# TensorE's walk over sixteen experts: straight code replaced by a loop of four experts a pass

### Which function is being tuned?

```python
def hier_moe(h, wr_g, br_g, wr_e, br_e, w_gate, w_up, w_down):
    ...
    y = jnp.zeros_like(h)
    for e in range(N_EXPERTS):
        hid = jax.nn.silu(h @ w_gate[e]) * (h @ w_up[e])
        y = y + (hid @ w_down[e]) * combine[:, e:e + 1].astype(h.dtype)
    return y
```

### What does the change do?

TensorE's code for the sixteen experts stood out in full, one copy for each expert, with sixteen register loads of block numbers ahead of it. Now a loop of three passes holds four experts, and a fifth, straight copy of four follows for the last ones. Each expert loads three registers of its own (more, first, end) from counts_i when its turn comes. The inner loop counts from 0 to more and adds first to each number. The waits for weights are worked out from the loop's register. The transposes of block 0 come right after the wait for the router. The matmuls, their order and the other engines are as before.

```diff
--- before.py
+++ after.py
@@ -531,13 +531,8 @@
 
 
             slots, _ = slot_before[("exp", l)]
-            v = v % 4
             u = 3 * (v % 2)
             return slots[u], slots[u + 1], slots[u + 2] if v < 2 else SLOTS + v - 2
-
-        def expert_fill(e, j):
-
-            return e // 4 + 1 if j == 2 else e // 2 + 1
 
         def expert_weights(s, k):
             whole = ring[:, s, :] if s < SLOTS else spare_slots[s - SLOTS]
@@ -909,6 +904,7 @@
                     last = [k for k in made if place[k][0] == b][-1]
                     emptied(pe, last)
                 pe.wait_ge(routed[l], 1)
+                turn_rows(0)
                 def first_half(g, v):
 
                     wg, wu = [expert_weights(s, 8) for s in expert_slots(l, v)[:2]]
@@ -922,40 +918,48 @@
                     mm.then_inc(gu_full[l], 1)
                     turn_rows(g + 1)
 
-                def down_before(g, e):
+                def down_before(g, v):
 
                     pe.wait_ge(hidt_ready[l], g)
-                    down(expert_weights(expert_slots(l, e)[2], 4))
-
-                def weights_landed(e, j):
-
-                    s = expert_slots(l, e)[j]
-                    pe.wait_ge(slot_in[s], 16 * (filled[s] + expert_fill(e, j)))
-
-
-                ends = [pe.value_load(counts_i[0:1, 2 * N_EXP + e:2 * N_EXP + e + 1], min_val=2, max_val=MAX_BLOCKS)
-                        for e in range(N_EXP)]
-                turn_rows(0)
+                    down(expert_weights(expert_slots(l, v)[2], 4))
+
+                def weights_landed(four, v):
+
+                    slots = expert_slots(l, v)
+                    for s in slots[:2]:
+                        pe.wait_ge(slot_in[s], 32 * four + 16 * (filled[s] + v // 2 + 1))
+
+                def expert(four, v, last):
+
+                    more = pe.value_load(counts_i[0:1, bass.ds(4 * four + v, 1)], min_val=1, max_val=N_TOK // BLOCK)
+                    first = pe.value_load(counts_i[0:1, bass.ds(4 * four + (N_EXP + v), 1)], min_val=0,
+                                          max_val=MAX_BLOCKS)
+                    end = pe.value_load(counts_i[0:1, bass.ds(4 * four + (2 * N_EXP + v), 1)], min_val=1,
+                                        max_val=MAX_BLOCKS)
+                    s = expert_slots(l, v)[2]
+                    pe.wait_ge(slot_in[s], 16 * four + 16 * (filled[s] + 1))
+                    pe.sem_inc(pe_steps, 1)
+
+                    with pe.Fori(0, more) as i:
+                        first_half(first + i + 1, v)
+                        down_before(first + i + 1, v)
+                        turn_hidden(first + i + 1)
+                    if not last:
+                        weights_landed(four + (v + 1) // 4, (v + 1) % 4)
+                        first_half(end, (v + 1) % 4)
+                    down_before(end, v)
+                    if not last:
+                        turn_hidden(end)
+
                 weights_landed(0, 0)
-                weights_landed(0, 1)
                 first_half(0, 0)
                 pe.sem_inc(y_full[l], 1)
                 turn_hidden(0)
-                for e in range(N_EXP):
-                    weights_landed(e, 2)
-                    pe.sem_inc(pe_steps, 1)
-
-                    with pe.Fori(ends[e - 1] + 1 if e else 1, ends[e]) as g:
-                        first_half(g, e)
-                        down_before(g, e)
-                        turn_hidden(g)
-                    if e + 1 < N_EXP:
-                        weights_landed(e + 1, 0)
-                        weights_landed(e + 1, 1)
-                        first_half(ends[e], e + 1)
-                    down_before(ends[e], e)
-                    if e + 1 < N_EXP:
-                        turn_hidden(ends[e])
+                with pe.Fori(0, N_EXP // 4 - 1) as four:
+                    for v in range(4):
+                        expert(four, v, False)
+                for v in range(4):
+                    expert(N_EXP // 4 - 1, v, v == 3)
                 n_all = pe.value_load(counts_i[0:1, 3 * N_EXP:3 * N_EXP + 1], min_val=1, max_val=MAX_BLOCKS)
                 pe.wait_ge(y_ready[l], n_all + 1)
                 pe.wait_ge(hgt_ready[l], n_all + 1)
```

### What did one profiled run look like?

The page is one execution under the profiler, slowest core; times in us unless marked ns, Lnnn a source line. Parts: engine busy times, 40 slices in busy tenths (PEclk is TensorE's granted clock), DMA queues, the critical chain, the costliest instruction groups (busy, mean ns, idle before and its releaser), DMA issues.

```text
span 1388.5 us, 27911 instructions
## 1 busy us (share of the span) xinstructions
PE 1088.1 (78%) x11122; PEld 705.1 (51%) x11122; DVE 505.5 (36%) x945; ACT 350.0 (25%) x750; POOL 102.6 (7%) x96
## 2 busy tenths in 40 slices
PE   2688878987896398999998158899983888988880
PEld 0466665544444254555555147796643545454440
DVE  0661313675344133223232584016723322222123
ACT  1431203554421021112121331306721112111111
POOL 2100000000100200000000332410001000000001
PEclk9899989999997599999999567899996899899895
DMA  9813567997645589998997352129007799999942
GB/s 293 278 50 108 225 229 229 293 259 300 208 189 212 202 323 345 394 372 332 387 351 276 124 160 91 46 81 322 7 3 273 263 390 385 391 385 389 385 168 103
DMA packets 89290, 340.86 MB, mean 245 GB/s; under 512 B 13723, under 2 KB 50665, under 8 KB 66663
## 3 DMA queue, kind: packets, MB, share of 16 engines
q1 hardware_dynamic: 61094, 292.70, 56.9%
q0 software_dynamic: 9568, 25.94, 6.1%
q10 hardware_dynamic: 18528, 20.73, 4.7%
HBM read 313.22 MB, written 26.13 MB: 244 GB/s over the span
## 4 chain that ended last, share of the span: by engine, by line
PE 44%; DMA 32%; DVE 10%; issue 4%; ACT 4%; ACTq 3%; POOL 1%; SPq 1%; DVEq 0%; POOLq 0%
PE bank L919 11%; DMA ring<-in_w_up_dram 11%; DMA ring<-in_w_mod_dram 10%; PE bank L783 8%; DMA big<-hbuf 8%; PE bank L872 6%; PE bank L781 5%; PE bank L903 4%; ACTq L1254 2%; PE bank L754 2%; PE bank L861 2%; PE bank L885 1%; PE bank L736 1%; PE bank L822 1%; PE bank L1017 1%
## 5 line engine op out<-in xcount | busy, mean ns | idle before, releaser
L919 PE MATMUL bank<-ring,big 128*32 128x256 f32 x4736 | 298.6, 408 | 36.4 <-DMA ring<-in_w_up_dram 34.4
L919 PEld LDWEIGHTS bank<-ring,big 128*32 128x32 f32 x4736 | 159.0, 117 | 147.7 <-issue 68.7
L783 PE MATMUL bank<-ring_parts,h_t_parts 128*128 128x384 f32 (+3 forms) x512 | 150.7, 374 | 27.3 <-DVE ring_parts L551 18.1
L1743 DVE TENSOR_TENSOR big<-big,bank 64x256 f32<-64x256 f32 x74 | 31.3, 423 | 269.4 <-ACT big L1243 269.4
L783 PEld LDWEIGHTS bank<-ring_parts,h_t_parts 128*128 128x128 f32 x512 | 101.3, 207 | 41.5 <-issue 28.6
L1733 DVE COPY big<-big 32x1024 f32 (+1 forms) x78 | 85.5, 1096 | 79.5 <-issue 35.7
L1243 ACT ACT_TABLE_LOAD x37 | 47.5, 1283 | 214.9 <-issue 198.0
L754 PE MATMUL bank<-cst,h_tok 128*128 128x128 f32 x368 | 58.1, 305 | 48.3 <-DVE h_tok L1292 39.8
L783 PE MATMUL bank<-ring_parts 128*128 128x384 f32 (+3 forms) x256 | 95.2, 372 | 0.0
L885 PE MATMUL bank<-cst,big 32*128 32x32 f32 x608 | 52.0, 226 | 49.2 <-DVE big L1733 49.1
L1243 ACT ACTIVATE big<-bank 64x256 f32<-64x256 f32 x74 | 27.9, 377 | 236.8 <-PE bank L919 185.3
(11 more groups left out here) (196 smaller groups left out, 1284.4 us busy)
## 6 DMA issues: line engine op xcount, KB each, us to landing
ring<-in_w_gate_dram SPq DMA_DIRECT2D x32, 2048.0 KB, 13.2
ring<-in_w_up_dram SPq DMA_DIRECT2D x32, 2048.0 KB, 18.7
ring<-in_w_mod_dram SPq DMA_DIRECT2D x24, 2048.0 KB, 15.0
ring<-in_w_down_dram SPq DMA_DIRECT2D x16, 2048.0 KB, 16.0
h_t<-in_w_down_dram SPq DMA_DIRECT2D x8, 2048.0 KB, 14.0
h_tok<-in_w_down_dram SPq DMA_DIRECT2D x8, 2048.0 KB, 11.7
big<-hbuf ACTq DMA_DIRECT2D x82, 128.0 KB, 10.3
hbuf<-big ACTq DMA_DIRECT2D x304, 32.0 KB, 7.6
```

The lines of the kernel that those rows point to most:

```text
L783: mm = pe.matmul(dst[:, lo:n], h[:, k, i * P:(i + 1) * P], w[:, k, lo:n], **flags)
L919: mm = pe.matmul(gu[32 * j:32 * j + 32, 0:256], hgt[:, k, :], w[:, k, 256 * (j % 2):256 * (j % 2) + 256], start=(k == 0), stop=(k == KD - ...
```

### How fast was the old version?

| | before |
|---|---|
| median of 3 runs | 1390.33 us (1386.43 to 1393.2) |
| the profiled execution | 1390.33 us, its span 1388.5 us, granted clock 0.894 |
| TensorE busy (matmul) | 1088.1 us, 78% |
| gate and up products, L919 and L903 down products | 298.6 and 67.7 us |
| queue q1 (weights) | 292.70 MB, 56.9% of 16 engines |
| queue q8 (instructions) | 82 packets, 1.34 MB, 0.4% |
| experts, layer 0 | about 474 to 771 us |
| experts, layer 1 | about 1082 to 1352 us |

### What happened to the run time?

Slower: a run takes 3.4% more time than it did.

The changed kernel takes 1437.09 us (median of 4 runs, 1433.58 to 1438.84), against 1389.07 us for the kernel before on the same chip: 1.034 times as long, 95% interval 1.0306 to 1.0373. It is 48 us slower.

A forecast was written before the change was run, and what follows sets the result against it. The prediction took nearly full transfers to bound both expert stages, with TensorE close behind. Loads added 7 us, jumps back 2 us and earlier block 0 transposes nothing: 9 us more, so 1399 us, range 1385 to 1419 us.

The forecast's parts named there:

- register loads: Between hidden transposes and next gate product: 0.9 us an expert, 29 us over both layers, 12 us on the chain, taken as 7.
- jumps back: TensorE's loop over four experts, two jumps in each layer: about 1 us each, half counting, adding 2 us.
- much dearer: Slower case in both expert stages: a jump or load costing far more than estimated would give 1420 us.
- The price of a load: TensorE's register loads at each expert: estimated 0.3 us a load; the wait for first rows only bounds it at 1.1 us.
- What of this counts: Both expert stages: some 40% of 29 us falls on the chain, 12 us, cut to 7 as full transfer queues absorb part.
- That transfers bound the stage and TensorE stands close behind: Both expert stages: DMA engines busy 0.95 to 0.96 of the time; TensorE does a block every 6.44 us without gaps that matter.
- The rival, that shorter code streams fewer instructions,: Expert stages: transfers absorb all added cost and fewer instructions shorten the weights' queue, about 1383 us; no separate chance given.

### Why was the prediction wrong?

The forecast was 9 us more, 7 for register loads and 2 for jumps back; the measured time is 48.0 us more. The main cause is the jump back over a body of four experts, taken four times. TensorE's sequencer spent 5.86 to 6.84 us in each of these branches, and with loads moved ahead the time rose from 1389.17 us without such a jump to 1403.17 us with one a layer and 1420.90 us with two, 31.7 us for four. The rest is the register loads at the borders: in straight code, three at each expert's turn cost 17 us (1401.48 against 1384.49 us). Together that is 31.7 + 17.0 = 48.7 us. Each of the two terms is known to some 9 us only, so it is partly luck that their sum meets the measured 48.0 us so closely; that both are there is clear of noise. Point by point:

- **The jumps back, forecast at about 1 us each of which half counts, 2 us in all: this is the step that failed.** The branches took 25.6 us in sum (6.84 + 5.86 + 6.60 + 6.34), over six times the price, and the share that counts was too small as well. The sequencer reached them only 0.4 to 1.6 us before the array ran dry (at the first jump, 559.9 against 561.5 us), so 21.6 of the 25.6 us became gaps. In the two kernels with loads moved ahead, four jumps and none, the profiles show what that does to the time: 53.9 us of "issue" gaps ahead of the gate and up and the down products against 19.2 us, 302.0 us of gate and up products against 299.7 us, and 17.4 us of waits for weights against 26.4 us. The spans are 28.7 us apart (1417.3 and 1388.6 us), the medians 31.7 us, and the four branches took 25.2 us. So about all of the branch time counts, and not half. The prediction named a jump or a load "much dearer" than its estimate as the way to a longer time, but priced that at 1420 us.
- **Why a jump is that long: it waits for code to be fetched.** Ten long branches are on record, in the changed kernel and in the two with loads ahead and two or four jumps. While each one lasted, one or two packets of 16 KB were fetched by the queue of instructions, and it ended 1.4 to 1.7 us after the last of them had landed; at the first jump of the changed kernel that packet ran from 564.36 to 565.31 us, and the branch ended at 566.73 us. The Trainium skill, Runtime: NRT & Kernel Launch, section Instruction fetch mechanics, says: "A taken branch whose target isn't in the current 2-page window forces a DMA fetch of the target page before execution can continue"; the trace agrees, with the packets and the 5.3 to 7.1 us above. Where between one block and four experts the price sets in was not tried, nor why the last packet of a branch starts only 1.3 to 4.5 us after the branch does; full DMA engines are a candidate (their share was 1.01 in the first branch), but no run has a jump with idle ones. The queue of instructions during the first and the fourth branch of the changed kernel (559.9:566.8 and 1271.7:1278; packets, MB, share of the DMA engines):

```profile
q8 instruction: 2, 0.03, 1.7%
...
q8 instruction: 1, 0.02, 1.1%
```

- **The loop as such costs nothing.** A branch that is not taken lasted 73 to 77 ns, and one pass without a jump took 1389.17 us where straight code took 1389.37 us. Short bodies show no such price either: in the kernel before, the branch of TensorE's inner loop over one block took 67 to 248 ns, with a median of 78, and that of SyncE's loop, which makes the same three passes over four experts with few instructions in each, 40 to 54 ns.
- **The price of a load, an estimate of 0.3 us from a bound of 1.1 us.** The load itself takes 0.30 us, and its register steps bring a load to about 0.47 us in straight code and, with the sums for its address, to 0.7 or 0.8 us in the loop. The estimate had the load and left the steps out. The trace of the kernel before had the answer, in the records of the sequencer for the line of its sixteen loads: a load of 295 to 928 ns, a register step of 146 and a check of 18. The gaps of three loads in straight code were 42.4 us and not 29.
- **What of this counts, forecast at 40% and then cut to 7 us.** The share fits and the cut was wrong: 17 us of time for 42.4 us of gaps is 40%, though with an interval of 9 to 27 us that close a match is partly luck. Much of the rest came back from the waits for weights, which fell from 34.4 to 17.8 us. In the changed kernel they are down to 3.8 us, so the slack of the transfers is nearly used up. Over the whole change TensorE has 84.1 us more of these gaps and 19.5 us more in the products, 103.6 us, and the span grew by 51.9: about half was absorbed.
- **That transfers bound the stage and TensorE stands close behind** was right for the kernel before, and the place was right too: the new gaps stand between the hidden transposes and the next gate product.
- **The clock was not in the sum.** Both prices are gaps in TensorE's work, and behind a gap products can be slow: the first gate and up products behind the four jumps took 6.27, 6.50, 6.08 and 5.63 us, where most take 3.66. In the profiled executions the gate and up products took 298.6 us before, 303.0 us with the loads in straight code and 318.1 us in the changed kernel, so 19.5 us more for the same work. The jumps are not the main part of this: with the loads moved ahead inside the passes and all four jumps kept it was 302.0 us. The rest goes with the many gaps of about 2 us that the loads leave at the borders of the changed kernel; that is read from these profiles, one of each kernel, and was not tried by itself. Waits for weights slow the products as well: in the kernel before, one that had waited 4.24 us took 6.43 us.
- **The rival, that shorter code streams fewer instructions,** fell: the changed kernel holds TensorE's code for an expert eight times a layer (four in the loop and one straight copy of the four) in place of sixteen, and still moved 91 packets in place of 82. So the loop fetches its body again at each pass, and a jump adds a little over two packets: there were 82 with no jump, 87 with two and 91 with four.

### What carries over to other kernels?

Before code is rolled into a loop, ask how long the body is, and look up what a taken branch costs on that engine, in the records of its sequencer: here a body of one block cost 0.08 us a turn and one of four experts 5.3 to 7.1 us, and the loop fetched no less code. Load a register behind work that has just been handed to the array and not at a border where the array runs dry: three loads at each of 32 borders cost 17 us there and 5 us one step earlier. A gap in TensorE's work is paid twice where the clock falls in it, so read the durations of the products behind it as well.

### What did the runs show of the hardware?

- A taken branch over a long body took 5.3 to 7.1 us on TensorE's sequencer (ten jumps in three runs), the same instruction not taken 73 to 77 ns. Each of the ten ended 1.4 to 1.7 us after a packet of instructions had landed. The Trainium skill, Advanced Engine Details and Errata, section Control Flow Timing, puts a compare-and-branch at about 108 ns; the trace has 67 to 78 ns for most of the short and the not taken ones, and the long ones are another case.
- TensorE's sequencer runs ahead of the array, and how far decides what a load costs. In the changed kernel the loads of one border began at 515.4 us, while the down product was still running, and the gap was 1.10 us. At another they began at 537.8 us, behind transposes that had themselves waited for VectorE until 537.62 us, and the gap was 2.25 us.
- In a gap of 8.1 us the granted clock went from 1.00 to 0.50, from 2.4 to 1.2 GHz, and the next product took 6.27 us. In the changed kernel gaps of 1.1 us left the product at 3.66 us, and behind those of about 2 us it was 3.66 us in some places (a gap of 2.33 us) and 5.35 us in others (2.25 us).
